# Output staging buffers, half-width rotary tables and order slack in a one-launch diffusion transformer step

### Which function is being tuned?

```python
h = modulate(y, norm1_w, sh1, sc1)              # RMSNorm, adaLN scale and shift from c @ w_ada
z = h @ w_in                                    # (n, 5120): q, k, v, u, g
q, k = rms_norm(q, q_norm_w), rms_norm(k, k_norm_w)   # per head map, 64 wide
new_k.append(k); new_v.append(v)                # prompts only: outputs state_k, state_v
q, k = apply_rope(q, cos, sin), apply_rope(k, cos, sin)   # sample tokens only
att = diff_attention(q, k_all, v_all, lam, subln_w, lam_init)
sgu = spatial_gating(u, g, sgu_norm_w, w_s, b_s)
y = y + g1 * (jnp.concatenate([att, sgu], axis=-1) @ w_o)
h = modulate(y, norm2_w, sh2, sc2)
y = y + g2 * (jnp.square(jax.nn.relu(h @ w_ff1)) @ w_ff2)
```

### What does the change do?

- For passes 1 to 3, prompt K and V are staged in a new buffer `t3` in place of `t2`; pass 0 keeps `t2`. The model of the order holds `t3` for a further 6 us after its store.
- In passes 1 to 3 the tiles of a projection go in the order 0, 4, 6, 2, 8, 10, and not 0, 2, 4, ...
- The cosine and sine tables come in at 32 columns in place of 64, float32, one after the other through one buffer `tab`, which lies where `t3` lies. The halves are widened on VectorE. `rope` waits for `tab_ev`, which is the event that the tables are ready.
- In the order, the sum of the gate rows stands 6 us later than the model's arrival of `gp`.

```diff
+ROW_SLACK = 6000.0
+STORE_SLACK = 6000.0
...
-    rcos = din("rcos", [128, 16, 64]); rsin = din("rsin", [128, 16, 64])
+    rcos = din("rcos", [128, 16, 32]); rsin = din("rsin", [128, 16, 32])
...
+    t3s = Pool(S, [S.sbuf("t3", [128, 512], F32, SB + 12 * K)])
...
-    tab_s = S.sbuf("tab_s", [128, 16, 64], F32, z1 + 4096)
-    tab_c = S.sbuf("tab_c", [128, 16, 64], F32, z1 + 8192)
+    tab = S.sbuf("tab", [128, 16, 32], F32, SB + 12 * K)
...
-    PO, RP, CH, NX, EG = True, 20, 20, 18, 11
+    PO, RP, CH, NX, EG = 1, 20, 20, 18, 11
...
-               S.load(tab_c, rcos, "rcos"), S.load(tab_s, rsin, "rsin")]
+               ]
...
     def tables(ops):
-        yield ops
         done = []
-        for (dst, src, n, w) in ((cosq, tab_c, 8, 0), (cosk, tab_c, 16, 2), (sinq, tab_s, 8, 1), (sink, tab_s, 16, 3)):
-            done.append(S.tt(dst, src[:, 0:n, :], qkw_t[:, w:w + 1, :].to_broadcast([128, n, 64]), ALU.mult))
+        ld = S.load(tab, rcos, "tab", cast=False)
+        yield ops + [ld]
+        yield [S.tt(dst.rearrange("p t (h d) -> p t h d", h=2), bview(tab[:, 0, 0:1], ((32, n), (0, 2), (1, 32))),
+                    bview(qkw_t[:, w, 0:1], ((0, n), (32, 2), (1, 32))), ALU.mult) for dst, n, w in ((cosk, 16, 2), (cosq, 8, 0))]
+        yield S.load(tab, rsin, "tab", cast=False)
+        for dst, n, w in ((sink, 16, 3), (sinq, 8, 1)):
+            for hf in range(2):
+                done.append(S.stt(dst[:, :, hf * 32:hf * 32 + 32], tab[:, 0:n, :], 2.0 * hf - 1.0,
+                                  qkw_t[:, w:w + 1, hf * 32:hf * 32 + 32].to_broadcast([128, n, 32]), ALU.mult, ALU.mult))
...
+    outs = [t2s] + [t3s] * 3
...
-                kf = yield t2s
+                kf = yield outs[p]
...
-                        kf.rearrange("p (t n) -> p t n", t=2), "sk").then(lambda: t2s.give(kf))
+                        kf.rearrange("p (t n) -> p t n", t=2), "sk").then(lambda: S.at(STORE_SLACK if p else 0.0, lambda: outs[p].give(kf)))
...
     def rope(zn, kind, ti, rb=None):
+        yield tab_ev
...
-            vf = yield t2s
+            vf = yield outs[p]
...
-            S.store(sv_rows, vf.rearrange("p (t n) -> p t n", t=2), "sk").then(lambda: t2s.give(vf))
+            S.store(sv_rows, vf.rearrange("p (t n) -> p t n", t=2), "sk").then(lambda: S.at(STORE_SLACK if p else 0.0, lambda: outs[p].give(vf)))
...
-            for t0 in range(0, 12 if k == "q" else 20, 2):
+            for t0 in (0, 4, 6, 2, 8, 10) + (() if k == "q" else (12, 14, 16, 18)):
...
+            yield ROW_SLACK
             gst = yield gsts
             yield S.red(gst, bview(gp, ((1, 32), (32, 4))))
```

More of the change, by code:

```diff
@@ L1676, in _rope @@
     sin = np.sin(ang).astype(np.float32)
-    sgn = np.concatenate([-np.ones(16), np.ones(16), -np.ones(16), np.ones(16)]).astype(np.float32)
-    lay = lambda a: np.ascontiguousarray(a[:, PM].reshape(16, 128, 64).transpose(1, 0, 2))
-    return lay(cos), lay(sin * sgn)
+    lay = lambda a: np.ascontiguousarray(a[:, PM][:, 32:].reshape(16, 128, 32).transpose(1, 0, 2))
+    return lay(cos), lay(sin)
 def _pack(w, n):
```

### Where does the old version spend its time?

One profiled execution on the slowest core, in us unless ns is written; L12 is line 12 of the kernel. 1 busy time (PEld: TensorE's weight loads), 2 busy tenths in 40 slices (PEclk: granted clock), 3 DMA queues, 4 the chain that ended last, 5 costly groups with the idle time before them and its releaser, 6 DMA issues.

```text
span 2468.6 us, 38377 instructions; the slowest of 8 cores (2458.5 to 2468.6 us)
## 1 busy us (share of the span) xinstructions
PE 2360.8 (96%) x16224; PEld 1355.0 (55%) x16224; DVE 1067.1 (43%) x2127; ACT 722.2 (29%) x1185; POOL 207.1 (8%) x376
## 2 busy tenths in 40 slices
PE   2479999999999999999999999999999999999999
PEld 2368888878788854444444444444444444444444
DVE  2148672753642154553201332332524626528347
ACT  3047675755655561222232001001010010010110
POOL 2101112111101030000110000000000000000000
PEclk7679999999999999999999999999999999999999
DMA  9996785676724176975662222222433423323346
GB/s 209 175 213 162 110 125 97 99 111 101 111 51 84 31 120 134 242 223 123 101 109 52 52 52 52 52 52 52 90 65 61 89 54 70 81 50 84 63 95 187
DMA packets 168727, 252.08 MB, mean 102 GB/s; under 512 B 101104, under 2 KB 106864, under 8 KB 154480
## 3 DMA queue, kind: packets, MB, share of 16 engines
q0 software_dynamic: 54240, 164.94, 38.5%
q1 hardware_dynamic: 114320, 84.69, 13.7%
HBM read 348.80 MB, written 32.67 MB: 155 GB/s over the span
## 4 chain that ended last, share of the span: by engine, by line
PE 90%; DMA 6%; DVE 1%; ACT 1%; another core or an unknown queue 1%; issue 0%; POOL 0%; SPq 0%; DVEq 0%; ACTq 0%; POOLq 0%
PE ps L452 90%; DMA ada<-wa 3%; DMA sk<-t 1%; DMA xt<-xs 1%; DMA gp<-gpart 1%; ACT xn L485 0%; DMA sv<-t 0%; PE ps L462 0%; ACT hT L485 0%; DVE t L507 0%; POOL ada L573 0%; DVE xn L514 0%; DVE hT L514 0%; ACT P L485 0%
## 5 line engine op out<-in xcount | busy, mean ns | idle before, releaser
L452 PE MATMUL ps<-hT,wf 128*128 128x512 bf16 x3072 | 665.0, 379 | 0.0
L452 PE MATMUL ps<-wf,aT 128*128 128x512 bf16 x3072 | 665.0, 379 | 0.0
L452 PEld LDWEIGHTS ps<-wf,aT 128*128 128x128 bf16 x3072 | 300.4, 98 | 362.2 <-issue 0.8
L452 PEld LDWEIGHTS ps<-hT,wf 128*128 128x128 bf16 x3072 | 300.1, 98 | 362.5 <-issue 0.8
L485 ACT ACTIVATE tm<-ps 128x512 f32<-128x512 f32 x192 | 114.4, 597 | 1030.8 <-PE ps L452 1030.8
L452 PE MATMUL ps<-wr,hT 128*128 128x256 bf16 x3072 | 377.0, 279 | 10.7 <-DVE hT L514 4.6
L507 DVE TENSOR_TENSOR aT<-tm 128x512 bf16<-128x512 f32 x192 | 132.7, 692 | 548.9 <-ACT tm L485 546.1
L485 ACT ACTIVATE P<-ps 128x1024 bf16<-128x1024 f32 x304 | 296.0, 1020 | 129.7 <-PE ps L452 129.4
L452 PEld LDWEIGHTS ps<-wr,hT 128*128 128x128 bf16 x3072 | 299.3, 100 | 60.1 <-issue 22.2
L507 DVE TENSOR_TENSOR acc<-acc,ps 128x512 f32<-128x512 f32 x216 | 148.6, 688 | 157.7 <-PE ps L452 156.8
L452 PE MATMUL ps<-VV,P 128*128 128x129 bf16 x2432 | 165.4, 221 | 4.7 <-DVE ot L536 4.4
(11 more groups left out here) (144 smaller groups left out, 1460.7 us busy)
## 6 DMA issues: line engine op xcount, KB each, us to landing
wf<-wf POOLq DMA_DIRECT2D x64, 1024.0 KB, 8.4
wr<-wa POOLq DMA_DIRECT2D x96, 256.0 KB, 6.6
ada<-wa POOLq DMA_DIRECT2D x32, 512.0 KB, 44.3
xt<-xs POOLq DMA_DIRECT2D x14, 1024.0 KB, 8.4
wr<-wqkv POOLq DMA_DIRECT2D x48, 256.0 KB, 9.4
x1d<-xw SPq DMA_DIRECT2D x12, 1024.0 KB, 5.9
x1b<-x1d SPq DMA_DIRECT2D x48, 256.0 KB, 3.4
wo<-wo POOLq DMA_DIRECT2D x32, 256.0 KB, 15.6
```

The costliest lines, as they stand in the source:

```text
L452: ins = e.matmul(o, lhsT=l, rhs=r, start=st, stop=sp, skip_group_check=True)
```

### What were the times without the change?

| | us |
|---|---|
| time before, median of 3 runs | 2655.47 |
| lowest and highest of the 3 | 2473.2 and 2754.0 |
| the profiled execution's own time | 2470.49 |
| its span, slowest core (core 3) | 2468.6 |
| spans of the 8 cores | 2458.5 to 2468.6 |
| TensorE (PE) busy | 2360.8 (96%) |
| VectorE (DVE) busy | 1067.1 (43%) |
| ScalarE (ACT) busy | 722.2 (29%) |

### What did the forecast say?

The prediction took PE to bound the kernel where the change acts. Holes and clock (10.4 us) plus 1 us at the start gave 11.4 us; less 3 us for new holes, 2470.5 - 8.5 = 2462 us, range 2445 to 2483 us.

### Did it help?

| | us |
|---|---|
| time after, median of 6 runs | 2461.2 |
| lowest and highest of the 6 | 2459.78 and 2463.71 |
| the profiled execution's own time | 2461.3 |
| its span, slowest core (core 7) | 2459.1 |
| spans of the 8 cores | 2451.1 to 2459.1 |

The median of before, 2655.47 us, was set by two of its three executions in which the clock of a die was lower; the ratio leaves such runs out and sets the after beside two others of before, 2473.2 and 2474.2 us. The kernel is faster by about half a per cent, some 12 us, and the interval leaves out 1. The profiled execution of before, 2470.49 us, lies some 3 us under that level, so the two profiled executions differ by only 9.2 us, their slowest cores by 9.5 us.

A forecast was written before the change was run, and what follows sets the result against it.

The forecast's parts named there:

- the two holes: PE idle at the prompt V store and at the gate partials read: 3.9 and 3.8 us expected back.
- the clock: Lower granted clock after the two PE holes: 0.6 + 1.0 + 1.1 = 2.7 us expected back.
- the start: Table loads at kernel start, 0.5 MB less while the DMA engines are full: 1 us of gain counted.
- new holes: PE holes opening elsewhere because the whole order is reshuffled: 3 us taken off the gain.
- PE sees only the holes, not the waits: At the 9.35 us store and 12.85 us read, PE is idle only 3.9 and 3.8 us, so only these count.
- The change takes the store out of the rotary scratch: Prompt V store, 9.35 us in the chain, leaves that scratch; PE's 3.9 us hole there should come back.
- At the start I count 1 us: Half-width tables save some 3 us of transfer; 1 us counted, since sine waits for the cosine table's use.
- The estimate from bytes: At the start, 0.5 MB less at about 165 GB/s is some 3 us of transfer.
- I take off 3 us for holes that open elsewhere: Reshuffling the whole order opens other PE holes: 3 us deducted from 11.4 us of gain.
- After each hole the granted clock is lower for a while: After the store and read holes, 3% of 21, 1% of 98 and 6% of 19 us: 2.7 us.
- The strongest way to the other side: Rope waits for tables; PE loses 15 to 20 us near 150 to 250 us; about 2490 us; no own chance.

### Where the prediction came out, and which of its steps failed

The kernel is faster, 0.995 of the time before [0.993, 0.997], because three stalls of TensorE (PE) shrank, each by another part of the change. In the profiled executions, as a mean of the eight cores, PE's idle time fell by 3.2 us around 545 us, where ScalarE waited for a store of prompt V; by 1.8 us after 640 us, where VectorE waited for the gate partials to come back from DRAM; and by 2.7 us in the first 200 us, where the DMA engines are 0.98 busy. The rest is clock: in and behind the holes the granted clock was 0.94 to 0.99 of 2.4 GHz, and in the same windows it is now 1.00. PE's busy time fell by 1.3 us as a mean of the cores.

The forecast was 2462 us, 8.5 us under the profiled execution of before (its own terms add up to 8.4); the median after was 2461.2 us. That it came so near is in part luck. The level of before that the ratio rests on is 2473.7 us and not 2470.5 us, so the gain is some 12 us (7 to 17 us by the interval): the forecast began 3 us too low and took off some 4 us too little. Against the median of before, 2655.47 us, 2462 us would even be a gain of 7%, where half a per cent was measured. And as a mean of the cores its terms missed in both directions and cancelled: the two holes gave 5.0 us and not 7.7, the clock 1.3 and not 2.7, the start 2.7 and not 1, and new holes took 0.4 and not 3. Between the two slowest cores alone the same terms read 6.9, 4.3, 1.5 and 3.2 us, so one profile on each side does not settle terms of this size.

**"PE sees only the holes, not the waits": right.** The prediction counted PE's idle time (3.9 and 3.8 us on the slowest core) and not the 9.35 and 12.85 us that the chain shows as DMA, nor the 37.0 us that VectorE waits for the gate rows. In the kernel after, PE is idle 0.7 and 0.0 us in those windows, and VectorE's waits are 2.5 us. Nearly all of them had cost nothing: with the slack for the gate rows alone they fell by 35 us, PE's idle time after 640 us by 1.8 us, and the ratio was 0.9974 [0.9953, 0.9995], a gain of 1 to 12 us.

**"The change takes the store out of the rotary scratch": the step that failed.** This was to close the hole at the store. The hole did close, from 3.6 us to 0.4 as a mean of the cores, but sharing with the rotary scratch was not what cost. With the new buffer alone PE was idle 3.9 us there, as much as before, and the ratio was 0.9981 [0.9956, 1.0005]. With the whole change, but that buffer handed on without slack and the tiles in the old order, PE was again idle 3.9 us there, and the median time was 2467.0 us and not 2461.2. Two prompt tiles in a row want the one buffer: the store took 11.0 and 12.4 us on one core of each of these two kernels, and ScalarE stood at the second copy, 4.54 us in the first of them. What closes the hole is the slack together with the order of the tiles; which of the two does it stays open. Nor is ScalarE's wait gone: it was 4.4 to 6.2 us on all eight cores, and is still 4.3 to 7.0 us on five. PE stood 1.4 to 3.1 us behind the late copy, and stands at most 1.0 us behind it now, since the new order has other matmuls for it in that time; this is read from the traces and was not tried by itself. A further 1.3 us of the old hole was not behind the store at all, but behind two short waits for ScalarE and VectorE that the new order does not have there.

**"At the start I count 1 us": too small.** PE lost 2.7 us less idle time before 200 us. The three kernels with the half-width tables had 90.6, 91.2 and 91.2 us of it, the five with the full ones 92.6 to 93.5 us, so the tables give 2.1 us as a mean. The estimate from bytes was the better one, and with the rate of that stretch (some 203 GB/s, where the prediction took 165 from a later one) 0.5 MB is 2.6 us by estimate. It was cut since the sine table must wait for the cosine table's use; but the sine table landed 8.6 us after its issue instead of 26.9, and both were used up by 76 us, before any rotary work. That it is the bytes, and not the other place of these loads in the order, was not tested.

**"I take off 3 us for holes that open elsewhere": open.** As a mean of the cores the idle time rose by 0.3 us from 200 to 530 us and by 0.1 us from 580 to 640 us; between the two slowest cores it rose by 3.2 us. The caution was not idle: with the tables alone PE lost 6.9 us in a window of core 0 near 370 us, at a store of 13.97 us, and the ratio was 0.9984 [0.9959, 1.0009], which cannot be told from no gain. With only the buffer, its slack and the tile order, the hole at the store closed and the read of the gate rows made one of 2.8 to 5.2 us on seven of the eight cores; the ratio was 0.9973 [0.9953, 0.9994].

**"After each hole the granted clock is lower for a while": right, its size uncertain.** It was put at 2.7 us. PE's busy time for the same matmuls fell by 4.3 us between the slowest cores, of which 3072 matmuls of the projections give 3.3 us (377.0 to 373.7), but by only 1.3 us as a mean of the cores.

**The strongest way to the other side, rope held back by the tables, did not come.** That rival put 15 to 20 us of loss between 150 and 250 us. From 200 to 300 us PE is idle 2.2 us and was idle 2.5; the tables are ready by 76 us, and the first rotary work starts near 200 us with and without the change.

### What carries over to other kernels?

When instructions are put in a fixed order by a model, look for the transfers whose landing varies most and leave room before their consumer, since an engine that runs in order stops whole at the first wait. A second buffer does not help if its users still come in a row: read the distance between two uses against the landing time of the store. A wait can also stay and cost nothing, if the order has other work ready for the bottleneck meanwhile. Price a long wait of a side engine by the idle time of the bottleneck in that window, with the lower clock behind it. Judge the parts of such a change together too, since one hole that closes can let the next one show. And take the level of before from several executions: here one profile was 3 us off, a third of the forecast gain.

### What did the runs show of the hardware?

The time from issue to landing of one kind of transfer varied much more than the order's model had it. That model gives a 256 KB store 1.9 us and its bytes at 315 bytes per ns, 2.7 us together. On the slowest core of each kernel the stores `sk` and `sv` took 2.1 to 9.6 us before, up to 13.2 us after, and up to 14.3 us with the buffer, its slack and the tile order alone. The read `gp`, of 8 KB, took 1.5 to 12.9 us in the kernel before:

```profile
L573 SPq DMA_DIRECT2D gp<-gpart x16: 315/327/629, 569.8 to 1270.9; - x16
...
DMA to landing us min/median/max: 1.5/3.5/12.9
```

The Trainium skill's page "DMA: Bandwidth & Descriptors", in its section "Latency and other measured facts", puts the access latency of HBM at 0.2 us on average and 2 us at high load; the landings here, which hold the transfer and its place in the queue too, go well past both. The DMA share was 1.05 while the store of 9.35 us was under way, and 1.23 during the read of 12.85 us. Whether it is the queue ahead of them or the memory that holds them, no run here tells apart.
